# Three reorderings in a transformer kernel: whole first loads, and two places in ScalarE's queue

### What is the reference?

```python
# layer A, per block of 128 queries
_, idx = lax.top_k(iscore, n_sel)
logits = jnp.einsum('bqngd,bqknd->bqngk', qg, ksel) * (HEAD_DIM ** -0.5)
wts = jax.nn.softmax(jnp.where(valid[:, :, None, None, :], logits, -jnp.inf), axis=-1)
o = jnp.einsum('bqngk,bqknd->bqngd', wts, vsel)
return (o * jax.nn.silu(gate)) @ w_o

# layer B, per block of 128 queries
log_om = jnp.where(strict, -jax.nn.softplus(z), 0.0)
suffix = lax.cumsum(log_om, axis=log_om.ndim - 1, reverse=True) - log_om
a = jnp.where(strict, jnp.exp(jax.nn.log_sigmoid(z) + suffix), 0.0)
o = jnp.einsum('bngqs,bsnd->bqngd', a, v)
return (o * jax.nn.silu(gate)) @ w_o
```

### What was edited?

In `sync_program`, `scalar_program`, `vector_program` and `tensor_program` the halves of the first quarter become one piece: two transfers fewer, one copy and one subtraction for a whole quarter of x and one each for its weights. In layer A the copies of the second group's transposed probabilities stand ahead of the last group's exponentials, and the first group's split ahead of a weight quarter's. In layer B the last group's exponentials (`weights(3)`) stand ahead of the second group's copy.

```diff
-    bring(m.x0t[:, 0:2, :], d.x_t[:, 0:2, :], m.s_first_x)
-    bring(m.raw[:, RAW_SLOT[0], 0:h], d.w["a_idx"][0, 0][:, 0:h], m.s_first_w)
-    bring(m.x0t[:, 2:4, :], d.x_t[:, 2:4, :], m.s_xt_landed[0])
-    bring(m.raw[:, RAW_SLOT[0], h:2 * h], d.w["a_idx"][0, 0][:, h:2 * h], m.s_landed[RAW_SLOT[0]])
-    for j in range(1, 4):
+    for j in range(4):
         bring(m.x0t[:, 4 * j:4 * j + 4, :], d.x_t[:, 4 * j:4 * j + 4, :], m.s_xt_landed[j])
         load_quarter(a_idx, 0, j, d.w["a_idx"][0, j])
...
-    for c in range(1, 4):
+    for c in range(4):
         act.wait_ge(m.s_xt_landed[c], 16)
         act.activation(m.xh[:, 4 * c:4 * c + 4, :], m.x0t[:, 4 * c:4 * c + 4, :], ACT.Copy).then_inc(m.s_x_high_ready, 1)
         high_unit("a_idx", 0, [c])
...
     probs_copied(0)
+    probs_copied(1)
     exps(3)
-    probs_copied(1)
     probs_copied(2)
+    group_high(0, m.s_a_ogt, m.s_a_xh)
     high_unit("a_out", 0, [2])
-    group_high(0, m.s_a_ogt, m.s_a_xh)
     probs_copied(3)
...
     group_high(0, m.s_b_ogt, m.s_b_xh)
     weights(2)
+    weights(3)
     group_high(1, m.s_b_ogt, m.s_b_xh)
-    weights(3)
     group_high(2, m.s_b_ogt, m.s_b_xh)
...
-        pe.wait_ge(m.s_first_x, 18)
-        pe.wait_ge(m.s_first_w, 18)
         for j in range(4):
-            if j:
-                pe.wait_ge(m.s_x_low_ready, j + 1)
-            quarter(st, 0, j, 0, 4 * j, j == 0, j == 3, middle=None if j else (lambda: pe.wait_ge(m.s_x_low_ready, 1)), whole=j > 0)
+            pe.wait_ge(m.s_x_low_ready, j + 1)
+            quarter(st, 0, j, 0, 4 * j, j == 0, j == 3)
```

More of the change, by code:

```diff
@@ L432, in memory @@
     m.s_xt_landed = [sem(f"x_t_landed_{c}") for c in range(4)]
-    m.s_first_x = sem("first_x_landed")
-    m.s_first_w = sem("first_weights_landed")
     m.s_x_landed = sem("x_landed")
@@ L656, in sync_program @@
     a_idx = PLAN["a_idx"]
-    h = 2 * a_idx.width
-    bring(m.x0t[:, 0:2, :], d.x_t[:, 0:2, :], m.s_first_x)
-    bring(m.raw[:, RAW_SLOT[0], 0:h], d.w["a_idx"][0, 0][:, 0:h], m.s_first_w)
-    bring(m.x0t[:, 2:4, :], d.x_t[:, 2:4, :], m.s_xt_landed[0])
-    bring(m.raw[:, RAW_SLOT[0], h:2 * h], d.w["a_idx"][0, 0][:, h:2 * h], m.s_landed[RAW_SLOT[0]])
-    for j in range(1, 4):
+    for j in range(4):
         bring(m.x0t[:, 4 * j:4 * j + 4, :], d.x_t[:, 4 * j:4 * j + 4, :], m.s_xt_landed[j])
@@ L2307, in tensor_program, with quarter @@
     lane = Lane(pe, m.s_pe_step)
-    def quarter(st, u, j, pair, x0, first, last, xh=m.xh, xl=m.xl, middle=None, whole=True):
-        if whole:
-            pe.wait_ge(m.s_raw_used, quarter_at(st, u, j) + 5)
+    def quarter(st, u, j, pair, x0, first, last, xh=m.xh, xl=m.xl, middle=None):
+        pe.wait_ge(m.s_raw_used, quarter_at(st, u, j) + 5)
         for kk in range(st.kq):
-            if not whole and kk == st.kq // 2:
-                pe.wait_ge(m.s_raw_used, quarter_at(st, u, j) + 5)
             if middle and kk == st.kq // 2:
```

### What does the profiler show before the change?

How to read it: one execution, slowest core, us unless ns; L and a number is a source line. 1 busy time by engine, 2 the same in 40 slices (tenths; PEclk the granted TensorE clock), 3 DMA queues, 4 the chain that set the end, 5 groups by cost and what they waited for, 6 DMA issues and landing times.

```text
span 2243.2 us, 24591 instructions
## 1 busy us (share of the span) xinstructions
PE 2186.6 (97%) x10387; PEld 1813.2 (81%) x10387; DVE 1444.3 (64%) x1422; ACT 1012.1 (45%) x998; POOL 5.9 (0%) x17
## 2 busy tenths in 40 slices
PE   8999999999999999999999999988999999999998
PEld 8878888777888777777888988876888888888887
DVE  5778666875766768777866676487545544544656
ACT  5443563433345733434464466544433433443442
POOL 0000000000000000000000000000000000000000
PEclk9999999999999999999999999999999999999999
DMA  7867648574986548658853325365656655655753
GB/s 272 311 242 271 243 150 331 217 285 172 346 300 229 188 170 322 248 215 313 347 208 105 131 86 187 124 235 194 217 195 214 239 188 204 246 188 195 268 180 127
DMA packets 73597, 499.36 MB, mean 223 GB/s; under 512 B 8976, under 2 KB 9488, under 8 KB 16656
## 3 DMA queue, kind: packets, MB, share of 16 engines
q1 hardware_dynamic: 73072, 497.66, 61.0%
q10 hardware_dynamic: 416, 0.13, 0.0%
HBM read 493.52 MB, written 4.24 MB: 222 GB/s over the span
## 4 chain that ended last, share of the span: by engine, by line
PE 92%; DVE 4%; ACT 2%; issue 1%; DMA 0%; SPq 0%; ACTq 0%; DVEq 0%
PE products L2323 68%; PE products L2334 13%; PE aside L2628 1%; PE transposed L2746 1%; PE transposed L2397 1%; ACT w_high L803 1%; PE transposed L2472 1%; DVE w_low L1396 1%; PE aside L2472 1%; PE transposed L2441 1%; DMA raw<-in_w_a_idx 0%; PE products L2733 0%; PE aside L2733 0%; PE aside L2914 0%; PE transposed L2905 0%
## 5 line engine op out<-in xcount | busy, mean ns | idle before, releaser
L1396 DVE TENSOR_TENSOR w_low<-raw,w_high 128x2048 fp32r<-128x2048 f32 (+3 forms) x359 | 797.4, 2223 | 621.3 <-ACT w_high L803 620.9
L803 ACT ACTIVATE w_high<-raw 128x2048 fp32r<-128x2048 f32 (+3 forms) x359 | 667.8, 1862 | 903.8 <-PE products L2323 798.6
L2323 PE MATMUL products<-w_high,x_high 128*128 128x512 f32 (+2 forms) x1856 | 717.6, 387 | 15.6 <-DVE w_low L1573 5.9
L2323 PE MATMUL products<-w_high,x_low 128*128 128x512 f32 (+2 forms) x1856 | 710.1, 383 | 0.0
L2323 PE MATMUL products<-w_low,x_high 128*128 128x512 f32 (+2 forms) x1856 | 709.6, 382 | 0.0
L2323 PEld LDWEIGHTS products<-w_high,x_high 128*128 128x128 f32 x1856 | 350.1, 189 | 83.5 <-issue 16.8
L2323 PEld LDWEIGHTS products<-w_high,x_low 128*128 128x128 f32 x1856 | 350.1, 189 | 66.6
L2323 PEld LDWEIGHTS products<-w_low,x_high 128*128 128x128 f32 x1856 | 350.3, 189 | 66.4 <-issue 1.7
L1410 DVE SCALAR_TENSOR_TENSOR raw<-raw,cond_row 128x2048 f32<-128x2048 f32 x96 | 219.3, 2285 | 0.0
L2334 PE MATMUL products<-w_high,x_high 128*128 128x512 f32 (+1 forms) x496 | 204.6, 413 | 13.2 <-DVE w_low L1396 6.4
L2323 PE MATMUL products<-w_high,u_high 128*128 128x512 f32 x496 | 193.7, 391 | 0.0
(11 more groups left out here) (433 smaller groups left out, 1503.1 us busy)
## 6 DMA issues: line engine op xcount, KB each, us to landing
raw<-in_w_mlp SPq DMA_DIRECT2D x128, 1024.0 KB, 4.9
raw<-in_w_mod SPq DMA_DIRECT2D x96, 1024.0 KB, 5.0
raw<-in_w_ple SPq DMA_DIRECT2D x32, 1024.0 KB, 6.5
raw<-in_w_a_qkv SPq DMA_DIRECT2D x24, 1024.0 KB, 5.7
raw<-in_w_b_kvq SPq DMA_DIRECT2D x24, 1024.0 KB, 6.3
raw<-in_w_a_gate SPq DMA_DIRECT2D x16, 1024.0 KB, 6.1
raw<-in_w_a_out SPq DMA_DIRECT2D x16, 1024.0 KB, 6.7
raw<-in_w_b_gate SPq DMA_DIRECT2D x16, 1024.0 KB, 5.8
```

The lines of the kernel that those rows point to most:

```text
L803: act.activation(m.hi[:, slot(st, u, j), 0:n], m.raw[:, RAW_SLOT[at], 0:n], ACT.Copy).then_inc(m.s_w_high, 1)
L1396: dve.tensor_tensor(m.lo[:, r, 0:n], m.raw[:, RAW_SLOT[at], 0:n], m.hi[:, r, 0:n].bitcast(F32), ALU.subtract).then_inc(m.s_raw_used, 1)
L2323: ins = pe.matmul(bank, x[:, x0 + kk, a], wt[(slice(None),) + w], start=first and kk == 0 and n == 0, stop=last and kk == st.kq - 1 and n ...
```

### How long did it take before?

| | |
|---|---|
| median of three runs | 2246.2 us |
| the profiled execution, its span | 2244.95 us, 2243.2 us |
| TensorE busy | 2186.6 us (97%) |
| VectorE busy | 1444.3 us (64%) |
| ScalarE busy | 1012.1 us (45%) |
| the chain that ended last | TensorE 92%, VectorE 4%, ScalarE 2% |
| memory read | 493.52 MB, 222 GB/s over the span |

### What was predicted before the run?

TensorE was taken to bound the kernel, busy 2186.6 of 2243.2 us, so only its waits could shrink. Layer A 1.8, layer B 1.8 and first loads 0.6 summed to 4.2 us: 2242.0 us, range 2239.4 to 2245.6.

### Did it help?

New time over old: 0.9966, so close to no change.

The changed kernel takes 2238.13 us, the median of nine runs (2236.38 to 2240.84), against 2246.16 us for nine runs of the kernel before. The ratio is 0.9966 (95% interval 0.9957 to 0.9975), so it is faster by 5.6 to 9.7 us; 4.2 us were forecast.

A forecast was written before the change was run, and what follows sets the result against it.

The forecast's parts named there:

- Layer A: Copying the second group's probabilities before the last exponentials removes TensorE's 1.79 us wait; the 1.36 us wait moves earlier; gain 1.8 us.
- Layer B: Last weights, no longer queued behind a copy, cut TensorE's 2.58 us wait to about 0.8 us; gain 1.8 us.
- First loads: First stage: fewer transfers and larger pieces land the last quarter 0.5 to 1 us earlier, before the 2.33 us gap; gain 0.6 us.
- No later wait swallows it: Stages behind the changed places show waits of at most 1.0 us, so no later wait swallows the gain.
- The case for a slower kernel: Whole first quarters land no sooner, TensorE's first unit ends 1 us later, other transfers cost 4 us more: 2247.4 us; slower 0.03.

### Why the prediction fell short

The direction held; the time, 2238.13 us, fell outside the range of 2239.4 to 2245.6 us, 4 us lower than forecast. The main cause: the prediction summed the lengths of waits and put the lower clock of TensorE behind them at nothing, without a reason, and the change also spared TensorE time at that clock. Over the timed runs the span fell by 8.2 us (2245.0, the mean of 48 runs of before taken with the experiments, to 2236.8). By the mean granted clock, 0.9922 before and 0.9938 after, about 3.6 us of this are the clock (17.5 to 13.9 us lost) and the rest, 4.6 us, are waits. Those 4.6 us are what the forecast of 4.2 us was about. The same split of the single parts, each against the runs of before timed beside it, puts the waits at 0.7 us with the whole loads alone (forecast 0.6), at 3.4 us with both layers' orders alone (forecast 3.6) and at 1.5 us with layer B's order alone (forecast 1.8), and the clock at another 3.0, 4.0 and 1.6 us. These are estimates from a clock on record to three digits.

**Layer A, forecast 1.8 us: held in the trace.** The copies put ahead of the exponentials removed the wait of 1.79 us, and the wait of 1.36 us for the split columns moved earlier at its length. In the trace the layer gives 2.14 us. It was not run alone.

**Layer B, forecast 1.8 us with 0.8 us of wait left: held in the trace; over the runs the layers gained more.** The trace shows 1.8 us and a wait of 0.82 us left. Moving the weights alone took the median from 2246.75 to 2242.88 us; the interval of that gain, 0.7 to 4.7 us, holds the forecast, but with both layers' orders alone the kernel took 2239.31 us, 4.9 to 11.0 us faster, clear of the 3.6 us forecast for them. The profiled run of before, from which the forecast was made, happened to keep its clock behind the old wait; two traces with that wait (2.58 and 2.57 us) did not. There the stretch from the wait to the output product is 5.2 instead of 3.58 us.

**First loads, forecast 0.6 us: the step that failed.** Its chain was right: the last quarter was taken up 1.12 us earlier, and TensorE started 3.1 us later at no cost. The size was not. TensorE's work now reaches the stage's second unit (its next block of products) just as the weights of that unit are ready, so the gap of 2.33 us closed, and the fourteen matmuls at the lower clock behind it went too, another 1.5 us. In the traces the stage gives 2.65 us; with the whole loads alone the kernel took 2243.38 us, 1.6 to 5.4 us faster than before. That the gap brings the slow stretch was tried both ways, with one trace each. Filled with 18 matmuls that nobody reads, with the second unit starting as it did, the slow matmuls were gone and layer A's first score update came 1.7 us earlier; with a wait of 3.94 us put into the changed kernel, thirteen matmuls of the second unit ran slowly again. But the 1.5 us are not lost in every execution: of four traces with the old, unfilled first stage, three have the slow stretch behind this gap, and one has it behind an earlier gap of 2.01 us, where it only shortened the wait that follows and the same score update also came 1.5 us earlier.

The Trainium skill has this as a rule, in "TensorE: Matmul & The Clock Gate", the section "HAM oscillation — how this bites in real kernels": waits of TensorE let its clock fall, and work at the lower level costs half the throttled time on top. This case agrees: matmuls of 276 columns started 0.23 instead of 0.127 us apart. The waits of that page's example are some 3 to 5 us long; here one of 2.33 us was followed by the slow stretch. The same page, in "What's actually happening", says that the monitor that sets this clock runs free of the kernel, so that where a change of clock falls depends on how the work lies against it. That fits layer B's wait with a slow stretch in two traces and without in a third; no run here tests the reason.

**"No later wait swallows it": held, on a premise that was too narrow.** The stages right behind the two layers show waits of at most 1.0 us (329 to 430 and 799 to 900 us), but further on TensorE waited up to 6.4 us in the trace of before. These waits gave nothing back: one went from 6.4 to 5.9 us, another pair from 1.5 to 2.4 us in total, and 0.8 us more came between 910 and 1541 us, in stages that the change leaves alone.

**The case for a slower kernel did not come.** Its figures do not add up to the 2247.4 us it ended at either: 1 us and 4 us more than the layers give make 2251.2 us, and 1 us and 4 us less the layers' 3.6 us make 2247.6 us.

What stays open: the clock's part of the layers' gain. With the layers' orders alone the five runs had a median of 2239.31 us, 7.5 us under before (4.9 to 11.0), while the trace accounts for 3.8 us. Filling both layers' waits with matmuls that nobody reads moved the median by 2.1 us, with an interval that holds zero. So it is shown that the lower clock follows layer B's wait in some executions; how often, and whether layer A's wait does the same, is not settled. Nor is it settled how much of the 3.6 us lies in the stages that were changed: between the two profiled runs the loss at the lower clock fell by 2.0 us, of which 1.7 us in the first stage, and it also moved by 1.7 us each way near 1000 and 1500 us, where nothing was changed.

### What carries over to other kernels?

Price a wait of TensorE at its length plus what the clock may cost behind it: here waits of about 2.3 to 2.6 us brought in some executions 1.5 us more, and nothing where a later wait took the loss up. Read the granted clock of the stretch behind a wait as well as the bracket in front of it, and do not take it from one profiled run alone, since the next may differ. Starting TensorE later is no loss when it then runs through without a gap up to the wait that ends the stage.

### What did the runs show of the hardware?

That a wait as short as 2.3 us can be followed by fourteen matmuls at 1.2 GHz, and that in the profiled run of before the fall came only about 1.4 us after TensorE had resumed (in three other traces with this first stage the first matmul behind the wait was slow already, at 12.96, 24.15 and 24.79), was not expected; nor that a busy share of 100% can hide it (29 matmuls against 42 in the same 5 us). The scatter of one kernel's runs goes with it in part: the 48 runs of before reach from 2242.68 to 2251.9 us, with mean clocks from 0.990 to 0.994, and over them span and clock correlate with -0.67. With whole quarters the last of the eight pieces was taken up 1.12 us earlier than the last of ten with halves, though the first piece, twice as large, was taken up 1.15 us later (4.83 to 3.68).
